# Moving the sample V sums behind the gates and twelve row additions into the second decode of a decoder-layer kernel

## The chip, the cores and the metric

The kernel runs on one core of one Trainium2 chip. The metric is device time in microseconds of one execution. The program is written engine by engine, with explicit semaphores, so each engine runs its own instruction list in order and waits where the text says so.

## The reference

One layer of a hybrid decoder runs for a prompt of 1024 tokens and for 8 sample tokens. After the mixer comes a product-key expert layer (PEER): each token scores 2 x 128 keys for each of 8 heads, keeps the 16 best pairs, and so picks 8 x 16 = 128 of 16384 experts. Only this layer matters here:

```python
q = (x @ w_query).reshape(T, PEER_HEADS, 2, PEER_HALF)
s = jnp.einsum('thpd,hpkd->thpk', q, sub_keys)
s1, i1 = lax.top_k(s[:, :, 0], PEER_TOPK)
s2, i2 = lax.top_k(s[:, :, 1], PEER_TOPK)
...
e_idx = jnp.take_along_axis(cand_i, top_pos, axis=-1)
gate = jax.nn.softmax(top_s, axis=-1)
...
a = jax.nn.gelu(jnp.einsum('thkd,td->thk', u_tab[eb], xb), approximate=False)
return jnp.einsum('thk,thkd->td', (gb * a), v_tab[eb])
```

The result is added to the residual, normalised, and written out.

## The kernel before

The prompt is cut in eight tiles of 128 tokens. Tiles 0 to 5 (768 tokens) are multiplied with all 128 blocks of 128 experts' U rows ("jobs"). For tiles 0 to 3 the V side is dense too: a matrix of gates is built, and 64 pairs of blocks are multiplied. Tiles 6 and 7 and the 8 samples are done by fetching: GpSimd's indirect DMA fetches, for one pick column, the 128 rows of a table that 128 tokens picked (128 x 1024 float, 512 KB), VectorE makes the dot product with U rows, and later adds the V rows, weighted, to `yt` (tile 6 and 7). Tiles 4 and 5 have dense U and fetched V rows. Their activations are read back one by one ("picks", 256 small indirect DMAs).

The work behind the mixer goes in blocks. At a block's end every engine waits for all the others.

- First key stage and first decode: queries, scores and top-16 of tiles 6 and 7 and the samples, beside the first jobs.
- Second key stage (about 950 to 1905 us): 108 jobs on TensorE. VectorE makes the low part of each job's U block (`u_low`, L1280), searches the top-16 (`Search`), makes 264 dot products (`dot`, L1922) and then adds the first `K2_ADDS` = 168 fetched V rows (`add`, L1929). `jobs(x)` spreads them over the `fill` slots of the search. Rows go through a ring of eight. At the end GpSimd fetches 8 more rows, one per sample (128 picks each). TensorE multiplies them with `wd` (weights, 8 columns; L1871), and VectorE adds the result to `ys` (L1967).
- Second decode (1905 to 1974 us): turns top-16 positions into expert numbers and gates. VectorE makes sixteen one-hot products for each of six tiles (L1580). TensorE turns four of them (L1515, L1519) and ScalarE copies these (L1534). Six more jobs run beside it.
- Gates (1974 to 2176 us): 24 jobs on 512 tokens, one-hot matmuls (L2048), ScalarE's copies, stores of 4 MB to `gate_scratch`. GpSimd issues 144 picks (L2004).
- The tail of the gate block (2176 to 2244 us): the last six jobs, and `TAIL` = 24 more fetched rows added by VectorE (L2132). SyncE waits for the last gate store (`saved`) before it loads the first two pairs of the down stage and stores the last jobs' activations (L1266). ScalarE's last copies (L1336) wait for earlier stores.
- Down stage (2244 us to the end): 64 pairs of blocks. VectorE makes the gated weights (`wf`, L2325) and the low parts (L2330, L2334), and adds fetched rows (L2347) by the schedule `due`: `KEPT` = 64 rows of tile 7 over pairs 1 to 16, and 256 rows of tiles 4 and 5 over pairs 16 to 62. GpSimd issues the rows (L2204) through a ring of eight. After each of them, from row 8 on, it issues two thirds of a pick (L2195), until the last 112 picks are out.

```python
FROM = [1, 16, 62]
DONE = [0, KEPT, NADD]
...
while c < min(NG2, PICKS + (n - RING + 1) * 2 // 3):
    pick(c)
```

Of the kernel before, what the change touches and what calls it, by code (L numbers as in the profile page):

```python
# [11 lines left out]
F32R = mybir.dt.float32r  # L12
U32 = mybir.dt.uint32
# [3 lines left out]
ALU = mybir.AluOpType  # L17
ACT = mybir.ActivationFunctionType
AX = mybir.AxisListType

P = 128
# [29 lines left out]
G0 = E_K1 + E_D1 + E_K2 + E_D2  # L51
K2_ADDS = 168
PICKS = 144
TAIL = 24
FULL, LATER, EARLY = range(3)
# [12 lines left out]
def rows(t):  # L68

    return P if t < NC else NS  # L70
# [143 lines left out]
def mixer_stages(nc, A, O, own, up, sb, ps, sem, keep, expire, ident, x2_dram, hs_dram, twin, late, first_query):  # L214
# [817 lines left out]
    old = expire()  # L1032
    hn_hi = sb(up, "hn_hi", [P, ND, T], F32R, side="right")
    with nc.sbuf_tensor("hn_lo_r", [P, ND, T], F32R, side="right") as hn_lo:
# [183 lines left out]
    old[1].close()  # L1218
    return hn_hi, hn_lo, hn_low32


def up_phase(nc, A, own, sb, ps, sem, ident, hn, x2_dram, hs_dram, g_dram, a_dram, a_late, ysb, yt, cols, idx, wt, gate_tok, picked, av, late,
             picks_dram, first_query, old):


    hn_hi, hn_lo, hn_low32 = hn
    ys = ysb[:NS, :]
# [5 lines left out]
    tok = sb(own, "tok", [P, GV - GT])  # L1233
    e3s = sb(own, "e3s", [P, 3, NS])
    pu = [ps(own, f"u_p{g}") for g in range(2)]
    u_in = [sem(f"u_in{i}") for i in range(3)]
# [232 lines left out]

    def decode(both, name, E0, E1, tiles, by_pe, by_tok, area):  # L1470

# [3 lines left out]
        with ExitStack() as st, nc.Block() as block:  # L1475
            K8 = PH * TOPK
            W = n * K8
            area = sb(st, name + "area", [P, 8 * W + VD]) if area is None else area
            ident_b = sb(st, name + "ident", [P, P], BF16)
# [9 lines left out]
            NP3 = sum(rows(t) for t in by_pe)  # L1489
            e3T = sb(st, name + "e3T", [P, 3, NP3])  # L1490
            idx_f = sb(st, name + "idxf", [P, 2 * NG2 + NS])
# [4 lines left out]
            PET = len(by_pe)  # L1496
            AHEAD = 2

            @block.sync
# [24 lines left out]
            @block.scalar  # L1524
            def _(act):
                nc.scalar.activation(ident_b[:, :], ident[:, :], ACT.Copy).then_inc(ident_done, 1)
                act.wait_ge(diff_done, 1)
                nc.scalar.activation(se[:, :, :, :], se[:, :, :, :], ACT.Exp).then_inc(exp_done, 1)
                for e in range(E0, E0 + AHEAD):
                    tile_out(act, e)  # L1530
                for i, t in enumerate(by_pe):
                    b, r = i % 2, rows(t)
                    act.wait_ge(t_done, i + 1)
                    nc.scalar.activation(e3T[:, :, i * P:i * P + r],  # L1534
                                         pt[b][:, 0:3 * P].rearrange("p (q n) -> p q n", q=3)[:, :, 0:r],
                                         ACT.Copy).then_inc(t_out, 1)
                    tile_out(act, E0 + AHEAD + i)
                for e in range(E0 + AHEAD + PET, E1):
                    tile_out(act, e)

            @block.vector
            def _(dve):
                v = nc.vector
                ch = Chain(dve, chain)
                if NC in tiles:
# [15 lines left out]
                a, b = ab[:, :, 0, :], ab[:, :, 1, :]  # L1561
                ch.link(v.tensor_copy(ab[:, :, :, :].rearrange("p t i k -> p (t i k)"),
                                      ab_u[:, :, :, :].rearrange("p t i k -> p (t i k)")))
                ch.link(v.tensor_scalar(a, a, -1.0, 0.0, ALU.add, ALU.max))
# [179 lines left out]
    with ExitStack() as both:  # L1744
# [4 lines left out]
        with ExitStack() as st, nc.Block() as block:  # L1749
# [13 lines left out]
            dots = sb(st, "s_dots", [P, NU])  # L1763
            wd = sb(st, "s_wd", [P, NS, NS])
            pq = [ps(st, f"s2_q{i}") for i in range(2)]
# [71 lines left out]
            def _(pe):  # L1837
# [20 lines left out]
                for s in range(NSEC):  # L1858
                    n = FIRST_U[s + 1] - FIRST_U[s]
                    for i, e in enumerate(range(FIRST_U[s], FIRST_U[s + 1])):  # L1860
# [4 lines left out]
                        tile_products(pe, e)  # L1865
                pe.wait_ge(wd_done, 1)
                pe.wait_ge(q_out, 2 * PH + 2 * NSEC)
# [35 lines left out]
            def _(dve):  # L1903
# [59 lines left out]
                se.ch.wait(se.ch.n)  # L1963
                dve.wait_ge(y_done, 1)
                dve.wait_ge(x_in, 16)
                for i in range(2):
                    v.tensor_tensor(ys[:, i * 512:(i + 1) * 512], pq[i][:NS, :], ys[:, i * 512:(i + 1) * 512],  # L1967
                                    ALU.add).then_inc(y_out, 1)
# [3 lines left out]
        decode((ti, tops, posn, None), "d2_", G0 - E_D2, G0, range(0, TG), list(range(TV)), list(range(TV, TG)), late)  # L1972


    g_late = late[:, :].rearrange("p (a b) -> p a b", b=SUB)
    with ExitStack() as st, nc.Block() as block:
# [20 lines left out]
        @block.gpsimd  # L1997
        def _(pool):

            acts = a_late.rearrange("e p (t o) -> (e p t) o", o=1)  # L2000
            for p in range(2):
                pool.wait_ge(l_out[p], 16 * (G0 // 2))
            for c in range(PICKS):
                nc.gpsimd.indirect_dma_start(  # L2004
                    out=picked[:, c:c + 1], out_offset=None, in_=acts,
                    in_offset=bass.IndirectOffsetOnAxis(ap=cols[:, NG2 + c:NG2 + c + 1].bitcast(U32), axis=0)
                ).then_inc(act_in[c // SUB], 16)
            pool.wait_ge(saved[0], 16 * NJ + 16)
            for n in range(TAIL):
                if n >= RING:  # L2010
                    pool.wait_ge(tail_done, n - RING + 1)
                c = K2_ADDS + n
# [82 lines left out]
        def _(dve):  # L2095
# [29 lines left out]
            for x, e in enumerate(range(R0 + 1, NJOB)):  # L2125
                u_low(dve, nc.vector, e, e)
                for n in range(TAIL * x // (NJOB - R0 - 1), TAIL * (x + 1) // (NJOB - R0 - 1)):
                    dve.wait_ge(tail_in[n % RING], 16 * (n // RING) + 16)
                    if n:
                        dve.wait_ge(tail_done, n)  # L2130
                    y, c = yt[:, (K2_ADDS + n) // NK, :], K2_ADDS + n
                    v.scalar_tensor_tensor(y, tail_ring[:, n % RING, :], wt[:, c:c + 1], y, ALU.mult,  # L2132
                                           ALU.add).then_inc(tail_done, 1)
# [4 lines left out]
def down_phase(nc, A, O, own, sb, ps, sem, x2_dram, g_dram, a_dram, a_late, ys, yt, cols, idx, wt, picked, late):  # L2138
# [6 lines left out]
    NQ = NP // SLOTS  # L2145
    KEPT = NG - K2_ADDS - TAIL
    NADD = KEPT + NG2
# [340 lines left out]
```

## Time and profile before

| what | us |
|---|---|
| median of three runs | 3060.39 (3058.54 to 3060.48) |
| the profiled execution's own time | 3057.8 |
| its span, first to last instruction | 3056.0 |
| TensorE busy | 2816.9 (92%) |
| VectorE busy | 2402.7 (79%) |
| ScalarE busy | 850.5 (28%) |
| GpSimd busy | 1334.7 (44%) |
| mean HBM traffic | 260 GB/s over the span |

Busy shares are means over stages that have different limits. A stage's own limit is found by its windows and waits, and so the rows below are read by stage.

### The profile page before, as it was taken

What the parts mean: (1) busy time and instruction counts of PE and PEld (TensorE: products, weight loads), DVE (VectorE), ACT (ScalarE), POOL (GpSimd) and SP (SyncE); (2) the same over time, 40 slices, a digit from 0 to 9 for tenths busy, and PEclk for the clock granted to TensorE, in tenths of its full rate; (3) what the DMA queues carried; (4) which work ended last, traced back from release to release, by engine and by line L of the source; (5) the groups of instructions that cost most, each with busy time, mean ns of one, the idle gap of its engine ahead of it and who ended that gap; (6) DMA issues with size and microseconds to landing.
All of it is one profiled execution on the core that took longest, in us unless ns stands there. A gap on an engine that the chain in (4) does not pass through costs nothing. (4 is left out here: it accounts for less than half of the span.)

```text
span 3056.0 us, 42913 instructions
## 1 busy us (share of the span) xinstructions
PE 2816.9 (92%) x15144; PEld 2442.0 (80%) x15144; DVE 2402.7 (79%) x5125; ACT 850.5 (28%) x1272; POOL 1334.7 (44%) x1088
## 2 busy tenths in 40 slices
PE   6999999988999999999999999899869988899997
PEld 4777777667998999999999997788658767677776
DVE  5676555543668989889779997999769888899998
ACT  4223333222321222222222222155322222222223
POOL 0000000000213656666446664177757687765551
PEclk9999999989999999999999999999989999999999
DMA  4111111123427999999889997279999999999994
GB/s 174 43 43 43 43 56 43 71 77 123 146 85 272 360 344 383 369 363 384 326 306 356 367 359 264 80 220 270 320 365 400 399 399 390 366 399 407 407 407 191
DMA packets 359877, 795.99 MB, mean 260 GB/s; under 512 B 34408, under 2 KB 165996, under 8 KB 357536
## 3 DMA queue, kind: packets, MB, share of 16 engines
q0 software_dynamic: 124832, 424.38, 36.4%
q1 hardware_dynamic: 168048, 331.75, 29.9%
q10 hardware_dynamic: 66832, 37.78, 4.2%
q8 instruction: 88, 1.44, 0.2%
q14 instruction: 77, 0.63, 0.1%
HBM read 695.62 MB, written 98.18 MB: 260 GB/s over the span
## 5 line engine op out<-in xcount | busy, mean ns | idle before, releaser
L1286 PE MATMUL u_p<-hn_hi,u_hi 128*128 128x384 f32 (+2 forms) x1856 | 626.9, 338 | 56.6 <-DVE u_lo L1280 30.7
L1287 PE MATMUL u_p<-hn_lo_r,u_hi 128*128 128x384 f32 (+2 forms) x1856 | 620.5, 334 | 0.0
L1288 PE MATMUL u_p<-hn_hi,u_lo 128*128 128x384 f32 (+2 forms) x1856 | 620.4, 334 | 0.0
L1791 POOL DMA_INDIRECT s_ring<-in_peer_u,row_idx x264 | 341.4, 1293 | 279.2 <-DVE s_dots L1922 152.3
L2249 PE MATMUL y_p<-v_hi,w_hi 128*128 128x512 f32 x1024 | 329.0, 403 | 89.5 <-DVE w_lo L2334 89.5
L1286 PEld LDWEIGHTS u_p<-hn_hi,u_hi 128*128 128x128 f32 x1856 | 352.7, 190 | 69.1 <-DVE u_lo L1280 35.6
L2204 POOL DMA_INDIRECT y_ring<-in_peer_v,late_cols x256 | 316.6, 1237 | 167.6 <-DVE y_late L2347 99.9
L2347 DVE SCALAR_TENSOR_TENSOR y_late<-y_ring,late_cols,y_late 128x1024 f32<-128x1024 f32 x256 | 329.1, 1286 | 52.1 <-DMA y_ring<-in_peer_v,late_cols 32.7
L1288 PEld LDWEIGHTS u_p<-hn_hi,u_lo 128*128 128x128 f32 x1856 | 352.7, 190 | 2.5
L1287 PEld LDWEIGHTS u_p<-hn_lo_r,u_hi 128*128 128x128 f32 x1856 | 352.7, 190 | 2.4
L1922 DVE CUSTOM_DVE_ANT_0 s_ring<-s_ring,yt 128x1024 f32<-128x1024 f32 x260 | 318.2, 1224 | 31.2 <-DVE s_dots L1922 2.2
L2251 PE MATMUL y_p<-v_lo,w_hi 128*128 128x512 f32 x1024 | 322.2, 396 | 0.0
L2254 PE MATMUL y_p<-v_hi,w_lo 128*128 128x512 f32 x1024 | 321.6, 396 | 0.0
L2249 PEld LDWEIGHTS y_p<-v_hi,w_hi 128*128 128x128 f32 x1024 | 194.3, 193 | 145.7 <-DVE w_lo L2334 83.0
L1791 POOL DMA_INDIRECT s_ring<-in_peer_v,row_idx x176 | 224.7, 1277 | 147.0 <-DVE yt L1929 100.9
L1329 ACT ACTIVATE act_tile<-u_p 128x384 f32<-128x384 f32 x196 | 95.9, 491 | 637.2 <-PE u_p L1288 618.8
L424 PE MATMUL pp<-late_r,xn_hi 128*128 128x512 f32 x512 | 221.4, 432 | 18.2 <-DMA ident<-in_ident 12.5
L2251 PEld LDWEIGHTS y_p<-v_lo,w_hi 128*128 128x128 f32 x1024 | 196.9, 192 | 42.5
L2254 PEld LDWEIGHTS y_p<-v_hi,w_lo 128*128 128x128 f32 x1024 | 196.4, 192 | 42.1
L1929 DVE SCALAR_TENSOR_TENSOR yt<-s_ring,row_weight,yt 128x1024 f32<-128x1024 f32 x168 | 215.5, 1283 | 14.9 <-DVE yt L1929 0.9
L2004 POOL DMA_INDIRECT late_cols<-late_act_scratch,late_cols x144 | 158.7, 1102 | 139.6 <-POOLq L1475 96.0
L425 PE MATMUL pp<-late_r,xn_hi 128*128 128x512 f32 x512 | 206.9, 404 | 0.0
(409 smaller groups left out, 5198.0 us busy)
## 6 DMA issues: line engine op xcount, KB each, us to landing
u_raw<-in_peer_ut SPq DMA_DIRECT2D x106, 512.0 KB, 7.0
act_scratch<-act_tile SPq DMA_DIRECT2D x128, 256.0 KB, 5.9
late<-in_peer_v SPq DMA_DIRECT2D x32, 1024.0 KB, 9.3
down_raw<-in_peer_v SPq DMA_DIRECT2D x32, 1024.0 KB, 9.3
hn_lo<-in_peer_ut SPq DMA_DIRECT2D x48, 512.0 KB
wp_raw<-in_w_heads SPq DMA_DIRECT2D x64, 256.0 KB, 3.5
late<-in_w_query SPq DMA_DIRECT2D x16, 1024.0 KB, 5.8
late_act_scratch<-act_tile SPq DMA_DIRECT2D x128, 128.0 KB, 6.6
```

The costliest lines, as they stand in the source:

```text
L424: mm(dst, xh[:, k, tok], wh[:, k, :], start=(k == 0), stop=False)
L1286: mm(b, uh[:, r % 3, k, :], hn_hi[:, k, t], start=(k == 0), stop=False)
L1287: mm(b, uh[:, r % 3, k, :], hn_lo[:, k, t], start=False, stop=False)
L1288: last = mm(b, ul[:, r % 3, k, :], hn_hi[:, k, t], start=False, stop=(k == ND - 1))
L1791: nc.gpsimd.indirect_dma_start(out=ring[:, s, :], out_offset=None, in_=src, in_offset=bass.IndirectOffsetOnAxis(ap=idx[:, column:column + ...
L1922: v.tensor_tensor_reduce(row, row, h, 1.0, 0.0, ALU.mult, ALU.add, dots[:, c:c + 1]).then_inc(dot_done, 1)
L1929: v.scalar_tensor_tensor(y, ring[:, n % RING, :], wt[:, n:n + 1], y, ALU.mult, ALU.add).then_inc(add_done, 1)
L2204: nc.gpsimd.indirect_dma_start(out=ring[:, n % RING, :], out_offset=None, in_=A["peer_v"], in_offset=bass.IndirectOffsetOnAxis(ap=at, axis ...
L2249: mm(py[t][i][:, :], wh[:, s, e, tok], vh[:, s, e, i * 512:(i + 1) * 512], start=a, stop=False)
L2251: mm(py[t][i][:, :], wh[:, s, e, tok], vl[:, s, e, i * 512:(i + 1) * 512], start=False, stop=False)
L2254: done = mm(py[t][i][:, :], wl[:, s, e, tok], vh[:, s, e, i * 512:(i + 1) * 512], start=False, stop=z)
L2347: v.scalar_tensor_tensor(into, ring[:, k % RING, :], weight, into, ALU.mult, ALU.add).then_inc(add_done, 1)
```

## The change

The 8 sample rows, their 16 matmuls and the addition to `ys` leave the end of the second key stage. They are put into the tail of the gate block: GpSimd fetches the 8 rows when the first half of the ring's memory is free, TensorE multiplies them after the first of the last six jobs, and GpSimd waits for that (`y_done`) before it fetches the tail's rows. VectorE adds the sums to `ys` after its third `u_low` there. The key stage adds 176 fetched rows in place of 168, and the tail adds 16 in place of 24.

Twelve more rows, which the down stage added, are added in the second decode: GpSimd fetches them through a ring of four, ScalarE multiplies each by its weight (two behind each of the six jobs), and GpSimd adds it to `yt` with `tensor_tensor`. `KEPT` so falls from 64 to 52. To make room, `ab_u` lies in columns of `hn_hi` that are no longer needed, `e3T` lies in the decode's area, and `wd` is kept longer.

```diff
-K2_ADDS = 168
+K2_ADDS = 176
-TAIL = 24
+MIDDLE = 12
+RING2 = 4
+TAIL = 16
...
-            ab_u = sb(st, name + "abu", [P, n, 2, K8], U32)
+            ab_u = hn_high32[:, 0:n, DENSE:SEQ].bitcast(U32).rearrange("p t (i k) -> p t i k", i=2)
...
+                for n in range(RING2):
+                    fetch(n)
+                for n in range(added):
+                    y = yt[:, (K2_ADDS + n) // NK, :]
+                    pool.wait_ge(weighted, n + 1)
+                    nc.gpsimd.tensor_tensor(y, y, fetched[:, n % RING2, :], ALU.add).then_inc(fetched_done, 1)
+                    pool.wait_ge(fetched_done, n + 1)
+                    fetch(n + RING2)
...
+                def weigh(e):
+                    for n in range(added * (e - E0) // (E1 - E0), added * (e - E0 + 1) // (E1 - E0)):
+                        row, c = fetched[:, n % RING2, :], K2_ADDS + n
+                        act.wait_ge(fetched_in[n % RING2], 16 * (n // RING2) + 16)
+                        nc.scalar.activation(row, row, ACT.Copy, scale=wt[:, c:c + 1]).then_inc(weighted, 1)
...
                 for e in range(E0 + AHEAD + PET, E1):
                     tile_out(act, e)
+                    weigh(e)
...
-                for n in range(NS):
-                    pool.wait_ge(add_done, K2_ADDS - RING + n + 1)
-                    gather(NDOT + K2_ADDS + n, A["peer_v"], NG + n)
...
-                for n in range(NS):
-                    pe.wait_ge(row_in[n], 16 * ((NDOT + K2_ADDS) // RING + 1))
-                    for i in range(2):
-                        last = nc.tensor.matmul(pq[i][:NS, :], wd[:, n, :], ring[:, n, i * 512:(i + 1) * 512],
-                                                start=(n == 0), stop=(n == NS - 1))
-                last.then_inc(y_done, 1)
...
             pool.wait_ge(saved[0], 16 * NJ + 16)
+            for n in range(NS):
+                nc.gpsimd.indirect_dma_start(
+                    out=tail_ring[:, n, :], out_offset=None, in_=A["peer_v"],
+                    in_offset=bass.IndirectOffsetOnAxis(ap=idx[:, NG + n:NG + n + 1], axis=0)).then_inc(tail_in[n], 16)
+            pool.wait_ge(y_done, 1)
             for n in range(TAIL):
...
-            for e in range(R0, NJOB):
+            tile_products(pe, R0)
+            pe.wait_ge(wd_done, 1)
+            pe.wait_ge(bank_out, 2 * NSTEP * NSUB + 4)
+            for n in range(NS):
+                pe.wait_ge(tail_in[n], 16)
+                for i in range(2):
+                    last = nc.tensor.matmul(pg[i][:NS, :], wd[:, n, :], tail_ring[:, n, i * 512:(i + 1) * 512],
+                                            start=(n == 0), stop=(n == NS - 1))
+            last.then_inc(y_done, 1)
+            for e in range(R0 + 1, NJOB):
                 tile_products(pe, e)
...
                 u_low(dve, nc.vector, e, e)
+                if x == 2:
+                    dve.wait_ge(y_done, 1)
+                    dve.wait_ge(x_in, 16)
+                    for i in range(2):
+                        v.tensor_tensor(ys[:, i * 512:(i + 1) * 512], pg[i][:NS, :], ys[:, i * 512:(i + 1) * 512],
+                                        ALU.add).then_inc(y_out, 1)
...
-    KEPT = NG - K2_ADDS - TAIL
+    KEPT = NG - K2_ADDS - MIDDLE - TAIL
```

## Rows read from the trace of the kernel before

**Rows 1.** Windows: busy us of each engine by stretch, granted clock, DMA share, GB/s.

```profile
core 0: us, PE busy (x) PEld busy (x) DVE busy (x) ACT busy (x) POOL busy (x), PEclk, DMA share, GB/s
1541.00:1880.00 339.00, 322.83 (x1899) 319.45 (x1897) 317.15 (x660) 77.11 (x119) 215.20 (x168) 0.98 0.97 357
1906.00:1974.00 68.00, 59.33 (x418) 58.08 (x417) 62.13 (x140) 16.50 (x25) 0.00 (x0) 0.96 0.26 82
2176.00:2244.00 68.00, 39.55 (x150) 30.49 (x148) 36.40 (x29) 8.90 (x12) 28.82 (x26) 0.79 0.95 348
2262.00:2430.00 168.00, 163.09 (x708) 134.47 (x707) 146.96 (x138) 45.55 (x45) 124.89 (x103) 0.98 1.03 400
2430.00:2700.00 270.00, 237.28 (x974) 190.38 (x973) 234.50 (x212) 62.11 (x62) 214.82 (x182) 0.94 1.01 386
2700.00:3010.00 310.00, 283.64 (x1205) 226.67 (x1206) 293.89 (x266) 78.93 (x81) 171.94 (x139) 0.99 1.02 400
```

**Rows 2.** Timeline, end of second key stage: start, us, instruction [idle before, releaser].

```profile
1879.76 1.21 DVE L1280 TENSOR_TENSOR u_lo<-u_raw,u_hi 128x1024 fp32r<-128x1024 f32 x1
...
1889.64 13.90 PE L1871 MATMUL s_q<-s_ring,s_wd 128*8 128x512 f32 x32
...
1903.63 1.28 DVE L1967 TENSOR_TENSOR ys<-s_q,ys 8x512 f32<-8x512 f32 x2 [19.07 <-issue]
1905.23 0.96 DVE L1550 TENSOR_TENSOR late<-tops 128x768 f32<-128x768 f32 x1 [0.33 <-PEq L1749]
```

**Rows 3.** Waits of VectorE, 1541 to 1890: us in total, times, longest.

```profile
DVE u_lo L1280 <- ACT u_hi L1275: 6.6, 3, 3.4
```

**Rows 4.** Timeline in the first key stage, where GpSimd makes two-input subtractions.

```profile
857.07 2.29 DVE L1385 TENSOR_TENSOR late_r<-late,late_r 128x2048 fp32r<-128x2048 f32 x1 [4.73 <-ACT late_r L1381]
858.06 3.55 POOL L1280 TENSOR_TENSOR u_lo<-late_cols,u_hi 128x1024 fp32r<-128x1024 f32 x1 [11.66 <-ACT u_hi L1275]
879.79 2.35 POOL L1280 TENSOR_TENSOR u_lo<-u_raw,u_hi 128x1024 fp32r<-128x1024 f32 x1 [2.84 <-ACT u_hi L1275]
```

**Rows 5.** Timeline of the second decode.

```profile
1918.39 5.45 DVE L1580 SCALAR_TENSOR_TENSOR d_oh<-late 128x256 bf16<-128x256 f32 x16
...
1969.85 0.49 ACT L1329 ACTIVATE act_tile<-u_p 128x384 f32<-128x384 f32 x1 [3.71 <-PE u_p L1288]
...
1973.67 0.43 DVE L1631 CAST gate_parts<-late 128x512 f16<-128x512 f32 x1
```

**Rows 6.** Waits of VectorE, 1905 to 1975.

```profile
DVE d_oh L1580 <- PE d_t L1519: 4.9, 3, 3.7
```

**Rows 7.** Groups by line: one ScalarE copy of 128 x 1024.

```profile
L2277 ACT ACTIVATE v_hi<-late 128x1024 fp32r<-128x1024 f32 x64 | 64.3, 1052 | 92.9 <-PE y_p L2254 76.7 <-DMA late<-in_peer_v 15.2 <-DVE y_ss L2315 0.9
```

**Rows 8.** Timeline of the gate block's tail.

```profile
2187.65 1.28 DVE L2132 SCALAR_TENSOR_TENSOR yt<-gbuf,row_weight,yt 128x1024 f32<-128x1024 f32 x1 [9.58 <-DMA gbuf<-in_peer_v,row_idx]
...
2219.76 6.83 DVE L2132 SCALAR_TENSOR_TENSOR yt<-gbuf,row_weight,yt 128x1024 f32<-128x1024 f32 x5
...
2228.59 0.39 SPq L134 DMA_DIRECT2D late<-in_peer_v  x1
2232.18 12.06 SPq L1266 DMA_DIRECT2D act_scratch<-act_tile  x4
...
2242.66 1.23 ACT L1336 ACTIVATE act_tile<-u_p 128x512 f32<-128x512 f32 x2 [32.40 <-DMA act_scratch<-act_tile]
```

**Rows 9.** Waits of TensorE, 2262 to 2430 (pairs 2 to 16 of the down stage).

```profile
PE y_p L2249 <- DVE w_lo L2334: 4.9, 1, 4.9
```

**Rows 10.** GpSimd's groups, 2430 to 2700: busy us, mean ns, idle before them.

```profile
L2204 POOL DMA_INDIRECT y_ring<-in_peer_v,late_cols x111 | 136.5, 1230 | 33.8 <-issue 30.8 <-DVE y_late L2347 3.1
L2195 POOL DMA_INDIRECT late_cols<-late_act_scratch,late_cols x71 | 79.7, 1122 | 21.6 <-issue 21.6
```

**Rows 11.** Timeline, a pair with five row additions, from `wf` to the next.

```profile
2930.53 1.29 DVE L2325 TENSOR_TENSOR wf<-down_raw 128x512 f32<-128x512 f32 x2
...
2941.92 1.28 DVE L2325 TENSOR_TENSOR wf<-late 128x512 f32<-128x512 f32 x2
```

More of the change, by code:

```diff
@@ L1032, in mixer_stages @@
     old = expire()
-    hn_hi = sb(up, "hn_hi", [P, ND, T], F32R, side="right")
+    with nc.sbuf_tensor("hn_hi_r", [P, ND, T], F32R, side="right") as hn_hi:
+        pass
+    hn_high32 = sb(up, "hn_hi", [P, ND, T], side="right")
     with nc.sbuf_tensor("hn_lo_r", [P, ND, T], F32R, side="right") as hn_lo:
@@ L1218, in mixer_stages @@
     old[1].close()
-    return hn_hi, hn_lo, hn_low32
+    return hn_hi, hn_lo, hn_high32, hn_low32
 def up_phase(nc, A, own, sb, ps, sem, ident, hn, x2_dram, hs_dram, g_dram, a_dram, a_late, ysb, yt, cols, idx, wt, gate_tok, picked, av, late,
              picks_dram, first_query, old):
-    hn_hi, hn_lo, hn_low32 = hn
+    hn_hi, hn_lo, hn_high32, hn_low32 = hn
     ys = ysb[:NS, :]
@@ L1234, in up_phase @@
     e3s = sb(own, "e3s", [P, 3, NS])
+    wd = sb(own, "s_wd", [P, NS, NS])
     pu = [ps(own, f"u_p{g}") for g in range(2)]
@@ L1468, in run, with decode @@
                 ch.mark(v.max_index(place(q)[:, 8:16], best(q)[:, 8:16], crest[:r, q, :]))
-    def decode(both, name, E0, E1, tiles, by_pe, by_tok, area):
+    def decode(both, name, E0, E1, tiles, by_pe, by_tok, area, added=0):
         ti, tops, posn, turned = both
@@ L1477, in decode @@
             W = n * K8
-            area = sb(st, name + "area", [P, 8 * W + VD]) if area is None else area
+            NP3 = sum(rows(t) for t in by_pe)
+            area = sb(st, name + "area", [P, 8 * W + VD + 3 * NP3]) if area is None else area
             ident_b = sb(st, name + "ident", [P, P], BF16)
@@ L1488, in decode @@
             e_tok = sb(st, name + "e_tok", [P, len(by_tok), 2, NK])
-            NP3 = sum(rows(t) for t in by_pe)
-            e3T = sb(st, name + "e3T", [P, 3, NP3])
+            e3T = area[:, 8 * W + VD:8 * W + VD + 3 * NP3].rearrange("p (q n) -> p q n", q=3)
             idx_f = sb(st, name + "idxf", [P, 2 * NG2 + NS])
@@ L1497, in decode, with _, fetch @@
             AHEAD = 2
+            fetched = sb(st, name + "rows", [P, RING2, D]) if added else None
+            fetched_in = [sem(f"{name}row_in{i}") for i in range(RING2)]
+            weighted, fetched_done = sem(name + "weighted"), sem(name + "added")
+            @block.gpsimd
+            def _(pool):
+                def fetch(n):
+                    if n >= added:
+                        return
+                    c = K2_ADDS + n
+                    nc.gpsimd.indirect_dma_start(
+                        out=fetched[:, n % RING2, :], out_offset=None, in_=A["peer_v"],
+                        in_offset=bass.IndirectOffsetOnAxis(ap=idx[:, c:c + 1], axis=0)
+                    ).then_inc(fetched_in[n % RING2], 16)
+                for n in range(RING2):
[6 more added lines that the diff above has]
+                    fetch(n + RING2)
             @block.sync
@@ L1537, in _ @@
                     tile_out(act, E0 + AHEAD + i)
+                    weigh(E0 + AHEAD + i)
                 for e in range(E0 + AHEAD + PET, E1):
                     tile_out(act, e)
+                    weigh(e)
             @block.vector
@@ L1561, in _ @@
                 a, b = ab[:, :, 0, :], ab[:, :, 1, :]
-                ch.link(v.tensor_copy(ab[:, :, :, :].rearrange("p t i k -> p (t i k)"),
-                                      ab_u[:, :, :, :].rearrange("p t i k -> p (t i k)")))
+                ch.link(v.tensor_copy(ab[:, :, :, :].rearrange("p t i k -> p t (i k)"),
+                                      ab_u[:, :, :, :].rearrange("p t i k -> p t (i k)")))
                 ch.link(v.tensor_scalar(a, a, -1.0, 0.0, ALU.add, ALU.max))
@@ L1763, in up_phase @@
             dots = sb(st, "s_dots", [P, NU])
-            wd = sb(st, "s_wd", [P, NS, NS])
             pq = [ps(st, f"s2_q{i}") for i in range(2)]
@@ L1865, in _ @@
                         tile_products(pe, e)
-                pe.wait_ge(wd_done, 1)
-                pe.wait_ge(q_out, 2 * PH + 2 * NSEC)
-                for n in range(NS):
-                    pe.wait_ge(row_in[n], 16 * ((NDOT + K2_ADDS) // RING + 1))
-                    for i in range(2):
-                        last = nc.tensor.matmul(pq[i][:NS, :], wd[:, n, :], ring[:, n, i * 512:(i + 1) * 512],
-                                                start=(n == 0), stop=(n == NS - 1))
-                last.then_inc(y_done, 1)
             @block.scalar
@@ L1963, in _ @@
                 se.ch.wait(se.ch.n)
[L1964 to L1968, printed above, removed]
         eb = sb(own, "e_half", [P, 2, VD], F16, side="right")
         gp = sb(own, "gate_parts", [P, 2, VD], F16, side="right")
-        decode((ti, tops, posn, None), "d2_", G0 - E_D2, G0, range(0, TG), list(range(TV)), list(range(TV, TG)), late)
+        decode((ti, tops, posn, None), "d2_", G0 - E_D2, G0, range(0, TG), list(range(TV)), list(range(TV, TG)), late, MIDDLE)
     g_late = late[:, :].rearrange("p (a b) -> p a b", b=SUB)
@@ L2008, in _ @@
             pool.wait_ge(saved[0], 16 * NJ + 16)
+            for n in range(NS):
+                nc.gpsimd.indirect_dma_start(
+                    out=tail_ring[:, n, :], out_offset=None, in_=A["peer_v"],
+                    in_offset=bass.IndirectOffsetOnAxis(ap=idx[:, NG + n:NG + n + 1], axis=0)).then_inc(tail_in[n], 16)
+            pool.wait_ge(y_done, 1)
             for n in range(TAIL):
@@ L2011, in _ @@
                     pool.wait_ge(tail_done, n - RING + 1)
-                c = K2_ADDS + n
+                c = K2_ADDS + MIDDLE + n
                 nc.gpsimd.indirect_dma_start(
@@ L2126, in _ @@
                 u_low(dve, nc.vector, e, e)
+                if x == 2:
[4 more added lines that the diff above has]
+                                        ALU.add).then_inc(y_out, 1)
                 for n in range(TAIL * x // (NJOB - R0 - 1), TAIL * (x + 1) // (NJOB - R0 - 1)):
-                    dve.wait_ge(tail_in[n % RING], 16 * (n // RING) + 16)
+                    dve.wait_ge(tail_in[n % RING], 16 * (n // RING) + 32)
                     if n:
                         dve.wait_ge(tail_done, n)
-                    y, c = yt[:, (K2_ADDS + n) // NK, :], K2_ADDS + n
+                    c = K2_ADDS + MIDDLE + n
+                    y = yt[:, c // NK, :]
                     v.scalar_tensor_tensor(y, tail_ring[:, n % RING, :], wt[:, c:c + 1], y, ALU.mult,
```

## The prediction

> **What bounds the kernel now.** I read the windows by stage first, then the waits and the timeline of each stage that the change touches. The whole-span shares tell little: TensorE is the busiest, but each stage has its own limit.
>
> In the second half of the second key stage VectorE is busy 317 of 339 us and waits only 6.6 us for the high parts of U blocks; the rest is gaps of semaphores [rows 1, 3]. VectorE sets the pace there. At the end of the stage the reader is to see a queue in a row: the last `u_low` ends at 1880.97, TensorE's last job runs until 1889.6, then 13.9 us of sample matmuls, then VectorE's addition, which idled 19.07 us before it, and the decode starts at 1905.23 [rows 2]. In the decode VectorE is busy 62 of 68 us, and its waits for TensorE's turned tiles come to 4.9 us [rows 1, 6]. In the gate block's tail no compute engine is busy for more than 58% [rows 1]. VectorE's row additions end at 2226.6, but SyncE gets past the gate store only at 2228.6, its stores are out at 2244.2, and ScalarE's last two copies had idled 32.4 us for such a store [rows 8]. That queue sets the tail's end. In the down stage, pairs 2 to 16 are TensorE's: 163 of 168 us, with one stall of 4.9 us [rows 1, 9]. From 2430 to 2700 it is GpSimd that is full: 136.5 + 79.7 us busy and 33.8 + 21.6 us of issue gaps make 271.6 us in 270 [rows 10]. Behind that, when the picks are out, it is VectorE (294 of 310 us) [rows 1].
>
> **Key stage.** One more row addition costs its pitch, (6.83 - 1.28) / 4 = 1.39 us [rows 8], so eight cost 11.1 us. They are spread over a stretch in which VectorE hardly idles. The first of them can fall into its 6.6 us of waits, so I take 9 us of them as seen (bounds 4.5, all the waits used up, and 11.1). Removed from the end are 13.9 us of matmuls and the addition. The job before them ends at 1889.6 + 9 = 1898.6; ScalarE's last copy, SyncE's stores and the block's end take some 1.9 us more, an estimate from the 1.6 us between 1903.63 and 1905.23. The decode starts at 1900.5 in place of 1905.2: -4.7 us (-9.2 to -2.6). The eight sample fetches that leave GpSimd's queue are replaced by eight ordinary ones, so its DMA load stays.
>
> **Decode.** ScalarE gets 12 multiplications at 1.05 us or a little more [rows 7]; it is busy 16.5 of 68 us [rows 1], so they hide. GpSimd was idle; per row it now has an addition and a fetch. The nearest row is its own two-input subtraction of the same shape: 2.35 us alone. With VectorE in a two-input operation it took 3.55 us: VectorE's ended at 859.36, GpSimd's at 861.61, 2.25 us later, so it had waited and then run at its own length [rows 4]. The two don't share, they exclude each other. No row shows VectorE coming second. Bounds: it pays nothing, or the whole 2.35 us each time. Its work here is nearly all two-input (96 of L1580, the `u_low`s), back to back [rows 5], so a GpSimd addition almost always meets one. I take the whole price, for the exclusion in the row is complete. Followed through the order, two additions per job hold VectorE up by 4.7 us; TensorE's lead and VectorE's 4.9 us of waits take the first of it, and then one-hots come late for TensorE and TensorE for ScalarE. So 12 x 2.35 = 28.2, less 4.9: +23.3 us (bounds 0 and 28.2).
>
> The Trainium skill (SBUF — State Buffer, Who interferes with whom) says that an operation of VectorE with two SBUF inputs and a reading GpSimd operation use one read interface, that whoever starts first has it for the whole instruction, and that the other blocks fully. By that rule the decode costs the +23.3 us taken above; if it held only when GpSimd comes second, it would cost the +3.7 us of the next paragraph. The trace agrees in the one direction that it shows, 3.55 against 2.35 us.
>
> If VectorE pays nothing, a smaller end remains: the last two rows are weighed only after the last job's copy, which ended at 1970.3 [rows 5]. Two multiplications overlap two additions: 1970.3 + 1.05 + 2 x 2.35 + some 1.3 for the fetch's place between = 1977.4 against VectorE's 1974.1, +3.3; the block's end makes it about +3.7 us. The strided `ab_u`, `e3T` and `wd` cost nothing if the casts keep their rate; at worst some 2 us in both decodes, as one such instruction takes 0.96 us for 768 elements [rows 2].
>
> **Tail.** The fetched bytes are the same (8 + 16 rows for 24), but the 16 now start behind `y_done`. The first row lands at 2187.65; 16 matmuls take 13.9 us, and TensorE has idled some 5 us before, in a stretch whose granted clock averages 0.79 [rows 1, 2, 8], so I take `y_done` at 2203.5. VectorE had waited 9.58 us for the first row, under the old load [rows 8]; I take some 8 us from `y_done` to the first of the new ones, so VectorE's chain starts near 2211.8 in place of 2187.65. It is 16 x 1.39 + 4 x 1.2 + 1.3 = 28 us long and ends near 2240, against 2226.6 before. This is the late chain; the cover is the old store queue up to 2244.2. What is queued behind the wait: `u_low` of the third job, and by it SyncE's last U load, then the pair loads; the gate store, with fewer rows beside it, is through by then. The last `u_low` ends near 2234, TensorE needs until 2241, the last copy and store 2242.5, where the old stores were out at 2244.2: -2 us (-3 to +10.5).
>
> **Down stage.** Twelve additions, 16.7 us of VectorE and 6.3 MB, leave pairs 1 to 16, which are TensorE's. What can be won is the stall, -4.9 us (0 to -4.9). But picks are tied to row numbers: 12 fewer rows there leave 8 picks for the full stretch behind. There 12 more rows at 1.53 and 8 picks at 1.42 us take 29.7 us [rows 10]; VectorE would pass 12 rows in 26.3 (5.57 rows per pair; 11.4 us with five [rows 11], 11.4 + 0.57 x 1.39 = 12.2 with 5.57). That is +3.5 us (0 to +11.4), and together -1.4 us.
>
> **Sum:** -4.7 + 23.3 - 2 - 1.4 = +15.2 us on the profiled execution's 3057.8, 3073.0. The median of the runs lies 2.6 above that execution, so on it: 3075.
>
> **Rivals.** The first: VectorE isn't held up (not slower): GpSimd then only finds gaps or yields. For it: no row shows VectorE second. Against it: the exclusion in [rows 4]. Then -4.7 + 3.7 - 2 - 1.4 = -4.4, 3056. The kernel isn't slower from the point where the decode grows by less than 8.1 us.
> The second: the down stage gives the rows back in full: 12 x 1.39 = 16.7 us in place of 1.4. For it: VectorE and DMA are near their limits there (147 of 168 us; 400 GB/s). Against it: TensorE's 163 of 168. With the decode's loss 3060; without it 3041.
> The third: the sample matmuls run at half clock: 13.9 becomes 27.8 us if TensorE stays at 1.2 GHz after its idle stretch. `y_done` then comes 12 us later, and the cover is gone: the tail costs +10.5. With the decode's loss 3088.
>
> **How the numbers follow.** The forecast (decode's loss, small gain below) has 0.60, its own range is 3065 to 3086. The first rival has 0.18, the second 0.17 (0.07 with the loss, 0.10 without it), the third 0.05. A measurement of this kernel tells about 0.2% (6.1 us) from no change. Slower: forecast and third rival, 0.65. Same: 3056 and 3060 lie within 6.1 us of 3060.39, 0.15 + 0.07 = 0.22. Faster: the second rival without the loss, 0.10, and the lower end of the first, 0.03. The range runs from 3053 to 3090: it leaves out 3041 and some of the ends.
>
> **What the profile would show.** The decode's start near 1900 and its length near 92 us in place of 69. One-hots of L1580 with gaps of some 2.35 us, or single ones that long, beside each GpSimd addition. The gate block's tail near 67 us; its additions starting near 2212 plus the shift. In the down stage, pairs 2 to 16 with TensorE as full as before and the stretch shorter by no more than the stall, and GpSimd full some 12 rows longer. Wrong, if GpSimd's additions and L1580 overlap with neither longer, or if pairs 2 to 16 get shorter with the rows.

## The result, and the profile after

Ten runs of the changed kernel have a median of 3070.77 us (3060.95 to 3083.9), beside 3060.2 of the kernel before (3055.47 to 3070.03, ten runs of the same session). The ratio is 1.0038, with a 95% interval of 1.0022 to 1.0054: slower by 6.7 to 16.5 us, where 3075 (3053 to 3090) was forecast. The profiled execution took 3079.67 us, its span is 3077.9 us; 22 us over the profile before is more than the medians say. Single executions scatter ahead of the change: the first decode begins between 894.5 and 913.4 us over all profiled kernels of this study, with the same work up to there. In these two it begins at 904.8 us before and 908.1 after, but at the key stage's first row addition they are level (1546.2 and 1546.4), so the 22 us arise behind it. Lengths of stages are compared here, not spans.

The windows of the changed kernel, which answer to [rows 1]: second half of the key stage, decode, tail, pairs 0 to 2, pairs 2 to 16, the stretch until the picks are out, and what follows it. The columns are those of [rows 1].

```profile
1550.20:1885.30 335.10, 312.13 (x1824) 308.75 (x1823) 317.60 (x635) 73.95 (x113) 215.81 (x167) 0.97 0.98 362
1900.80:1995.30 94.50, 62.83 (x420) 61.44 (x420) 92.48 (x142) 29.61 (x38) 63.03 (x25) 0.83 0.40 128
...
2197.20:2264.00 66.80, 52.76 (x179) 31.76 (x177) 27.25 (x24) 8.09 (x11) 24.34 (x24) 0.92 0.97 353
2264.00:2279.40 15.40, 10.51 (x37) 8.51 (x38) 13.18 (x14) 5.91 (x6) 12.14 (x9) 0.69 1.00 379
2279.40:2433.60 154.20, 154.20 (x682) 127.69 (x681) 127.54 (x121) 41.45 (x42) 107.90 (x82) 1.00 1.03 400
2433.60:2739.00 305.40, 263.63 (x1088) 211.89 (x1088) 256.18 (x233) 68.74 (x68) 244.72 (x197) 0.94 0.97 364
2739.00:3038.00 299.00, 275.21 (x1158) 219.94 (x1157) 282.63 (x257) 77.92 (x80) 163.82 (x133) 0.98 0.99 391
```

The decode is the long one: VectorE counts as busy for 92.5 of 94.5 us, with almost the work that took 62 before [rows 1]. Pairs 2 to 16 went the other way: TensorE is busy without a gap, at full clock.

VectorE's timeline of the decode, which answers to [rows 5]:

```profile
1912.93 3.33 DVE L1285 TENSOR_TENSOR u_lo<-u_raw,u_hi 128x1024 fp32r<-128x1024 f32 x1
1916.18 8.29 DVE L1619 SCALAR_TENSOR_TENSOR d_oh<-late 128x256 bf16<-128x256 f32 x16
...
1927.87 10.55 DVE L1619 SCALAR_TENSOR_TENSOR d_oh<-late 128x256 bf16<-128x256 f32 x16
...
1939.48 5.45 DVE L1619 SCALAR_TENSOR_TENSOR d_oh<-late 128x256 bf16<-128x256 f32 x16
...
1957.96 6.83 DVE L1636 TENSOR_TENSOR d_oh<-d_oh 128x2048 bf16<-128x2048 bf16 x3
...
1965.17 3.07 DVE L1641 COPY late_cols<-late 128x128 f32<-128x128 f32 x1
...
1969.30 17.51 DVE L1619 SCALAR_TENSOR_TENSOR d_oh<-late 128x256 bf16<-128x256 f32 x16
1986.84 2.41 DVE L1636 TENSOR_TENSOR d_oh<-d_oh 128x2048 bf16<-128x2048 bf16 x3
...
1989.63 0.22 DVE L1641 COPY late_cols<-late 128x128 f32<-128x128 f32 x1
```

GpSimd's, of the same stretch:

```profile
1912.83 2.35 POOL L1524 TENSOR_TENSOR yt<-yt,d_rows 128x1024 f32<-128x1024 f32 x1 [5.27 <-ACT d_rows L1563]
...
1939.45 20.73 POOL L1524 TENSOR_TENSOR yt<-yt,d_rows 128x1024 f32<-128x1024 f32 x1 [2.55 <-ACT d_rows L1563]
1960.45 1.63 POOL L1514 DMA_INDIRECT d_rows<-in_peer_v,row_idx  x1 [0.27 <-POOL yt L1524]
...
1974.04 9.80 POOL L1524 TENSOR_TENSOR yt<-yt,d_rows 128x1024 f32<-128x1024 f32 x4
```

The reader is to see the two exclude each other. GpSimd's first addition starts at 1912.83, 0.10 us ahead of VectorE's `u_lo`, which then takes 3.33 us in place of its usual 1.22. This is the direction that no row of before showed. Sixteen one-hots take 5.45 us alone; with GpSimd's additions among them they take 8.29 (one addition), 10.55 (two) and 17.51 (five). A copy of 0.22 us takes 3.07, and three `L1636` operations, 2.41 us alone, take 6.83. Added up, the lengthened operations of VectorE are 29.4 us longer, 2.45 us for each of the twelve additions; less the 4.9 us of waits that it had before [rows 6] that is 24.5 us, and the decode grew by 24.3. From 1939.45 it is GpSimd that stands: its addition lasts 20.73 us, while VectorE's operations follow one another at their normal lengths.

The tail's timeline of the changed kernel, which answers to [rows 8]: the sample matmuls, GpSimd's resumption, VectorE's first addition, SyncE's stores, ScalarE's last copies, the first instruction of the down stage.

```profile
2207.64 13.88 PE L2090 MATMUL g_p<-gbuf,s_wd 128*8 128x512 f32 x28 [2.55 <-DMA gbuf<-in_peer_v,row_idx]
...
2221.79 0.95 POOL L2040 DMA_INDIRECT gbuf<-in_peer_v,row_idx  x1 [14.86 <-PE g_p L2090]
...
2228.18 4.08 DVE L2175 SCALAR_TENSOR_TENSOR yt<-gbuf,row_weight,yt 128x1024 f32<-128x1024 f32 x3 [29.70 <-DMA gbuf<-in_peer_v,row_idx]
...
2242.63 20.86 SPq L1271 DMA_DIRECT2D act_scratch<-act_tile  x4
...
2261.93 1.21 ACT L1341 ACTIVATE act_tile<-u_p 128x512 f32<-128x512 f32 x2 [13.76 <-DMA act_scratch<-act_tile]
2263.98 0.07 DVE L2358 MEMSET y_ss<- 128x9 f32 x1 [5.18 <-PEq L1998]
```

### The profile page after: what moved, and what is told of

Same layout as the page of the kernel before. It is cut to its first block and busy times, and to the rows that moved or that the text cites. A ratio compares the mean times of both kernels' runs of the same rounds, so it can differ in the third digit from the quotient of the medians.

```text
span 3077.9 us, 42918 instructions
## 1 busy us (share of the span) xinstructions
PE 2826.1 (92%) x15144; PEld 2450.3 (80%) x15144; DVE 2416.7 (79%) x5113; ACT 861.6 (28%) x1284; POOL 1400.1 (45%) x1100
## 5 line engine op out<-in xcount | busy, mean ns | idle before, releaser
L1291 PE MATMUL u_p<-hn_hi_r,u_hi 128*128 128x384 f32 (+2 forms) x1856 | 629.0, 339 | 56.2 <-DVE u_lo L1285 33.6
L1293 PE MATMUL u_p<-hn_hi_r,u_lo 128*128 128x384 f32 (+2 forms) x1856 | 622.1, 335 | 0.0
L1291 PEld LDWEIGHTS u_p<-hn_hi_r,u_hi 128*128 128x128 f32 x1856 | 354.3, 191 | 68.6 <-DVE u_lo L1285 38.8
L1293 PEld LDWEIGHTS u_p<-hn_hi_r,u_lo 128*128 128x128 f32 x1856 | 354.2, 191 | 2.4
L1956 DVE SCALAR_TENSOR_TENSOR yt<-s_ring,row_weight,yt 128x1024 f32<-128x1024 f32 x176 | 225.9, 1284 | 15.1
```

The lines of the kernel that those rows point to most:

```text
L1291: mm(b, uh[:, r % 3, k, :], hn_hi[:, k, t], start=(k == 0), stop=False)
L1293: last = mm(b, ul[:, r % 3, k, :], hn_hi[:, k, t], start=False, stop=(k == ND - 1))
L1956: v.scalar_tensor_tensor(y, ring[:, n % RING, :], wt[:, n:n + 1], y, ALU.mult, ALU.add).then_inc(add_done, 1)
```

## The experiments

Stage lengths (us) of the profiled execution of each kernel. The decode runs from VectorE's first instruction in it to its first one-hot product in the gate block, the tail from GpSimd's first fetch there to VectorE's first instruction in the down stage. Pair 16 begins with VectorE's first `wf` of it, and "behind pair 16" runs from there to the end. Picks out: from the start of the down stage to the start of the last pick. Ratios are those of the runs to the kernel before on the same chip, five rounds each. Expectations in us take the kernel before at 3060; on the chip of e1 to e4 it took 3053.3, so these are compared by their difference.

| kernel | rows left below | ratio, 95% interval | decode | tail | pairs 0 to 16 | behind pair 16 | picks out |
|---|---|---|---|---|---|---|---|
| before | 64 | | 70.2 | 66.8 | 180.1 | 631.2 | 444.7 |
| changed | 52 | 1.0038 (1.0022 to 1.0054) | 94.4 | 66.8 | 169.6 | 644.3 | 475.1 |
| e1 samples alone | 64 | 0.9987 (0.9972 to 1.0002) | 70.3 | 67.3 | 180.4 | 631.9 | 445.6 |
| e2 decode rows alone | 52 | 1.0058 (1.0045 to 1.0071) | 95.0 | 67.2 | 170.0 | 638.2 | 468.6 |
| e3 narrow | 52 | 0.9971 (0.9955 to 0.9988) | 71.8 | 66.8 | 169.7 | 638.2 | 468.6 |
| e4 rows left out | 52 | 0.9952 (0.9935 to 0.9970) | 70.4 | 66.3 | 169.8 | 634.1 | 464.5 |
| e5 VectorE adds | 52 | 0.9992 (0.9973 to 1.0011) | 80.7 | 67.3 | 169.4 | 636.3 | 465.8 |
| e6 picks in tail | 64 | 0.9978 (0.9963 to 0.9994) | 70.4 | 68.6 | 178.8 | 625.9 | 362.8 |
| e7 picks, four rows | 60 | 0.9959 (0.9941 to 0.9976) | 73.0 | 74.5 | 175.3 | 625.6 | 370.2 |
| e8 change and picks | 52 | 1.0028 (1.0012 to 1.0043) | 94.5 | 68.5 | 168.9 | 628.1 | 383.5 |
| e9 fewer picks behind | 60 | 0.9970 (0.9952 to 0.9988) | 71.9 | 70.0 | 175.4 | 627.8 | 406.6 |

**One half of the change at a time.** e1 moves the samples and adds no row in the decode (its 12 rows stay in the down stage):

```diff
-MIDDLE = 12
+MIDDLE = 0
```

> The sample sums are moved, but no rows are added in the second decode (64 rows stay with the down stage). Theory (the move wins what the key stage loses in waiting, and the port costs the rest): the second decode starts near 1901 and keeps its 69 us, the gate block's tail stays at 66 to 67 us, the down stage at some 811 us: 4 to 5 us faster than before, about 3056. Rival (the new wait behind the gates is dear and only hidden by other things): the tail grows by 8 us or more, and the time is 3063 or above.

e2 does the other half: the samples stay at the key stage's end (not printed here: the matmuls and the addition to `ys` go back there too, and the tail gets its old form).

```diff
-K2_ADDS = 176
+K2_ADDS = 168
-TAIL = 16
+TAIL = 24
...
+                for n in range(NS):
+                    pool.wait_ge(add_done, K2_ADDS - RING + n + 1)
+                    gather(NDOT + K2_ADDS + n, A["peer_v"], NG + n)
...
```

> The sample sums stay at the key stage's end; the twelve rows are weighed by ScalarE and added by GpSimd in the second decode (168, 12, 24 and 52 rows). Theory: the decode takes 93 us in place of 69, the down stage gives back 0 to 5 us: 20 to 27 us slower than before, 3080 to 3087. Rival (the down stage gives back twelve rows in full, 16.7 us, and what lengthened the changed kernel lies elsewhere): 3060 to 3068.

The decode's 24 us come with the rows alone (70.2 against 95.0). e2 is 17.7 us slower than before (13.7 to 21.7): less than the 20 to 27 expected, but overlapping, and clear of its rival (0 to 8). In all nine kernels with the samples moved (changed, e1, e3 to e9) the stretch of the key stage's additions is 8.9 to 9.1 us longer and the time from the last addition to the decode 13.7 us shorter than before (15.6 us in place of 29.3). That is the forecast -4.7; e1's ratio, -4.0 us (-8.6 to +0.6), fits it, but alone is not told apart from no change.

**What in the rows costs the decode.** e3 lets GpSimd add 64 of the 1024 columns; fetches, weighing and every wait stay. e4 adds the twelve rows nowhere.

```diff
-                    nc.gpsimd.tensor_tensor(y, y, fetched[:, n % RING2, :], ALU.add).then_inc(fetched_done, 1)
+                    nc.gpsimd.tensor_tensor(y[:, 0:64], y[:, 0:64], fetched[:, n % RING2, 0:64], ALU.add).then_inc(fetched_done, 1)
```

> As the changed kernel, but each of GpSimd's twelve additions covers 64 of the 1024 columns (the other columns of these rows are left out of the sum); fetches, weighing, ring and waits are all there. Theory (VectorE pays the length of GpSimd's additions through the shared read port): the additions take under 0.6 us, the decode falls from 93 to 69 to 76 us, and the time to 3053 to 3062. Rival (the ring, the fetches or the weighing lengthen the decode): it stays above 85 us and the time above 3066.

```diff
-        decode((ti, tops, posn, None), "d2_", G0 - E_D2, G0, range(0, TG), list(range(TV)), list(range(TV, TG)), late, MIDDLE)
+        decode((ti, tops, posn, None), "d2_", G0 - E_D2, G0, range(0, TG), list(range(TV)), list(range(TV, TG)), late, 0)
```

> As the changed kernel, but the twelve rows are added nowhere (they are missing from the result): the price of the decode is gone and what the down stage gives back remains. Theory (TensorE's pairs 2 to 16 hide these rows): the down stage takes 806 to 815 us, against 811 before, and the time is 3051 to 3060. Rival (it gives them back in full): the down stage takes 794 to 797 us and the time is 3038 to 3043.

With narrow additions the decode is 71.8 us long, without rows 70.4. So of the 24 us between the changed kernel and e4, 22.6 go with the width of GpSimd's addition; fetches, DMA traffic and ScalarE's weighing together are at most 1.5. The groups of VectorE's one-hots, first in e3, then in the changed kernel:

```profile
L1619 DVE SCALAR_TENSOR_TENSOR d_oh<-late 128x256 bf16<-128x256 f32 x96 | 33.9, 431 | 5.3 <-PE d_t L1548 5.3
```

```profile
L1619 DVE SCALAR_TENSOR_TENSOR d_oh<-late 128x256 bf16<-128x256 f32 x96 | 52.7, 623 | 0.0
```

The 5.3 us of waits that e3 still has are used up in the changed kernel, as the forecast took them to be. By their ratios both kernels are faster than expected: e3 is 8.9 us below the kernel before (3.7 to 13.7; 7 below to 2 above was expected), e4 14.7 below (9.2 to 19.8; the theory said 0 to 9, the rival 17 to 22). e4's down stage took 803.9 us, 8.0 less than the mean of before and e1, between its theory (806 to 815) and its rival (794 to 797): the rows give back more there than the forecast's stall and less than their full price. Where, the part on the prediction shows.

**The same rows on VectorE.** e5 weighs and adds the twelve rows on VectorE, behind its `u_low`; GpSimd only fetches.

```diff
-                    nc.gpsimd.tensor_tensor(y, y, fetched[:, n % RING2, :], ALU.add).then_inc(fetched_done, 1)
...
+                    for m in range(added * i // len(ORDER), added * (i + 1) // len(ORDER)):
+                        y, c = yt[:, (K2_ADDS + m) // NK, :], K2_ADDS + m
...
+                        v.scalar_tensor_tensor(y, fetched[:, m % RING2, :], wt[:, c:c + 1], y, ALU.mult,
+                                               ALU.add).then_inc(fetched_done, 1)
```

> The changed kernel, but in the second decode VectorE weighs and adds the twelve rows itself, one scalar_tensor_tensor each behind its u_low; GpSimd only fetches, ScalarE weighs nothing. Theory (the decode's loss is what GpSimd's additions take from VectorE at about 2.35 us each): the same rows cost 1.39 us each, 16.7, less the 4.9 us of VectorE's waits, so the decode lasts some 82 us (70 before, 94.5 changed) and the kernel is some 12 us faster than the changed one, about as fast as the kernel before (ratio 0.995 to 1.003). Rival (the fetches and the DMA traffic in the decode hold it up, whoever adds): the decode stays at 90 us or more and the ratio is 1.003 or above.

Two groups of VectorE in e5's decode:

```profile
L1613 DVE SCALAR_TENSOR_TENSOR d_oh<-late 128x256 bf16<-128x256 f32 x96 | 32.7, 421 | 0.0
L1643 DVE SCALAR_TENSOR_TENSOR yt<-d_rows,row_weight,yt 128x1024 f32<-128x1024 f32 x12 | 15.4, 1282 | 0.7
```

The decode takes 80.7 us (82 expected). A row costs VectorE 1.28 us if it adds it and some 2.4 us of standing if GpSimd does ((17.51 - 5.45) / 5 in the last group): the idle engine's help is dearer than the work. By the ratios e5 is 14 us (0.0046 of 3060) below the changed kernel, and not told apart from the one before.

**Where the rows' worth went in the down stage.** e6 leaves all 64 rows there, moves the samples, and uses the wait for `y_done`, in which GpSimd idled 14.86 us, and the time behind the tail's rows for 22 picks.

```diff
-PICKS = 144
-MIDDLE = 12
+PICKS_AHEAD, PICKS_BESIDE, PICKS = 144, 154, 166
+MIDDLE = 0
...
+            for c in range(PICKS_AHEAD, PICKS_BESIDE):
+                pick(c)
             pool.wait_ge(y_done, 1)
...
+            for c in range(PICKS_BESIDE, PICKS):
+                pick(c)
```

> The sample sums moved and no row in the decode (64 rows stay in the down stage), and 22 picks more are issued in the gate block's tail, where GpSimd idles: ten of them between the sample fetches and the wait for y_done, twelve behind the tail's rows. Theory (behind pair 16 GpSimd is full and sets the pace until the picks are out): 22 picks at 1.42 us are 31 us less for GpSimd there; it is out of picks some 45 us earlier after the start of the down stage (about 400 in place of 444.7), and for each of the 6 pairs that VectorE then paces alone some 1.6 us are won: 8 to 12 us in the down stage. With -4.7 of the key stage 0.994 to 0.997. Rival (GpSimd only follows VectorE's ring there, or the tail pays for the picks): the down stage stays within 3 us of 811 or the tail grows by as much, 0.998 to 1.001.

e8 is the changed kernel with the same 22 picks:

```diff
-PICKS = 144
+PICKS_AHEAD, PICKS_BESIDE, PICKS = 144, 154, 166
...
```

> The changed kernel with its twelve rows added by GpSimd in the decode, and 22 picks more issued in the gate block's tail. Theory (the twelve rows were won in pairs 1 to 16 and partly lost behind, where GpSimd is full): the decode stays at 94 to 95 us, pairs 0 to 16 at some 169.5 us, the stretch behind gets 8 to 12 us shorter than in the changed kernel; ratio to the kernel before 0.999 to 1.002. Rival (what is lost behind pair 16 is VectorE's own work or memory, not GpSimd's): the stretch behind stays as in the changed kernel, 1.003 to 1.006.

Against the changed kernel the picks take 16.2 us off the stretch behind pair 16 in e8, and 10.1 against the mean of the five kernels with 52 rows (638.2). In e6 they take off 5.7 (631.55, the mean of before and e1, to 625.87) and 7.1 from the whole down stage, less than the 8 to 12 expected, though the picks were out 82 us earlier and not 45. Six pairs fewer ran beside a full GpSimd, but such a pair is 13.5 us long against 12.4 behind it (270.4 / 20 and 321.6 / 26, pairs 16 to 36 and 36 to 62 of the kernel before): 1.1 us apiece, and not 1.6. e6's ratio, 0.9978, is above the 0.994 to 0.997 expected and overlaps it, and its rival (0.998 to 1.001) isn't excluded by it. VectorE's waits for fetched rows, 2433.6 to 2739 us of the changed kernel and 2434 to 2710 us of e8:

```profile
DVE y_late L2390 <- DMA y_ring<-in_peer_v,late_cols: 41.1, 29, 3.6
```

```profile
DVE y_late L2397 <- DMA y_ring<-in_peer_v,late_cols: 24.5, 18, 3.4
```

So VectorE waits less for rows when GpSimd has fewer picks, and e8's rival (the stretch stays as it was) is out. A pick is both an instruction of GpSimd and a small DMA, and e8 takes away the two together. That it is GpSimd's time that counts is read from its groups between pair 16 and the last pick, first in e4, then in the changed kernel:

```profile
L2247 POOL DMA_INDIRECT y_ring<-in_peer_v,late_cols x118 | 144.6, 1225 | 36.6 <-issue 32.6 <-DVE y_late L2390 4.0
L2238 POOL DMA_INDIRECT late_cols<-late_act_scratch,late_cols x80 | 91.1, 1138 | 24.4 <-issue 24.4
```

```profile
L2247 POOL DMA_INDIRECT y_ring<-in_peer_v,late_cols x118 | 148.4, 1257 | 36.6 <-issue 33.2 <-DVE y_late L2390 3.4
L2238 POOL DMA_INDIRECT late_cols<-late_act_scratch,late_cols x80 | 97.7, 1221 | 24.4 <-issue 24.4
```

In all five kernels with 52 rows and no moved picks the instructions there are the same 118 and 80, GpSimd waits for VectorE for only 3.4 to 4.6 us, and the stretch behind pair 16 is the longer, the longer GpSimd is busy with them: 235.7 us in e4, 237.0 in e5, 239.4 in e2, 239.5 in e3 and 246.1 in the changed kernel, beside 634.1, 636.3, 638.2, 638.2 and 644.3. Why the same instructions take longer in one kernel than in another isn't shown.

e8's ratio, 1.0028 (1.0012 to 1.0043), lies above the 0.999 to 1.002 expected, and overlaps it. The tail pays 1.8 us for the picks in e6: GpSimd's last one ends at 2222.7, and the down stage begins 5.6 us later.

**A version below both.** e7 has e6's picks, and four rows in the decode, added by VectorE as in e5 (below, against e6); e9 leaves ten of the twelve picks behind the tail's rows to the down stage.

```diff
-MIDDLE = 0
+MIDDLE = 4
```

> As the kernel with 22 picks in the tail, and four rows are added in the decode by VectorE (60 rows stay in the down stage). Theory: four additions are 5.6 us in the decode, of which its 4.9 us of waits hide most, so it lasts 70 to 73 us; four rows less before pair 16 give about a third of the 10.4 us that twelve gave, 3 us. Some 2 us faster than with the picks alone, 0.993 to 0.997. Rival (VectorE's waits in the decode hide nothing, since they lie ahead of its additions): decode 76 us, no faster than with the picks alone.

```diff
-PICKS_AHEAD, PICKS_BESIDE, PICKS = 144, 154, 166
+PICKS_AHEAD, PICKS_BESIDE, PICKS = 144, 154, 156
```

> As the kernel with four rows added by VectorE and picks in the tail, but two picks instead of twelve stand behind the tail's rows. There GpSimd's last pick ended at 2236.1 and the block ended 5.4 us behind it, at 2241.5; the tail lasted 74.4 us in place of 66.8. Theory (the picks behind the rows, and what GpSimd has to finish behind the last of them, hold the block's end): the tail falls to 66 to 68 us; ten picks more in the down stage, of which each took some 0.26 us off it (5.7 us for 22), cost 2 to 3 us there. Some 4 us faster than with twelve, 0.993 to 0.996. Rival (the tail was long because its rows landed late, VectorE's chain ending at 2232.7): the tail stays at 72 us or more.

e7 is faster than both kernels: 3042.92 us beside 3053.7 of the kernel before on its chip, 0.9959 (0.9941 to 0.9976), as expected; its interval overlaps e6's, so a gain over e6 isn't shown. Four rows cost the decode 2.8 us and took 5.0 off pairs 0 to 16 (180.3, the mean of before and e1, to 175.3). The eight more of e5 cost the decode another 7.7 and took 5.9 off: beyond the few that VectorE's waits hide, a row costs there no less than it gives below. e7's tail is 7.7 us longer than that of before. e9 settles that only in part: 70.0 us lies between its two theories, since its rows landed late too (VectorE waited for twelve of the sixteen, in the changed kernel for four). Its picks cost 2.2 us below, as expected; its ratio, 0.9970, is above the 0.993 to 0.996 expected, overlaps it, and isn't told apart from e7's.

## Why the prediction was right, point by point

The forecast's direction and its main mechanism (VectorE pays for GpSimd's additions) held. Three of its four terms were off by 1 to 2.5 us, and these nearly made up for one another; inside the down stage two terms of opposite sign were each about half of what was measured. That the sum came out so near is in part luck.

- **Key stage: -4.7, measured -4.6 in the changed kernel** (additions 329.77 to 338.84 us, the rest 29.30 to 15.59). "The first of them can fall into its 6.6 us of waits, so I take 9 us of them as seen" was 8.9 to 9.1.
- **Decode: +23.3, measured +24.3 (e2: +24.8).** "I take the whole price" is borne out by e3 and e4. The Trainium skill (SBUF — State Buffer, Who interferes with whom) says that whoever issues first holds the shared interface for a whole instruction and the other is blocked. The trace agrees in both directions (VectorE's `u_lo` 3.33 in place of 1.22 us, GpSimd's subtraction 3.55 in place of 2.35 [rows 4]); the addition of 20.73 us goes beyond it, for it stood through 50 instructions of VectorE and not through one. The first rival (VectorE isn't held up) is out. The sign that the forecast named, single one-hots longer by such an addition, is there: eight of them took 2.55 to 3.28 us in place of 0.41. The step that failed is the pattern: "two additions per job hold VectorE up by 4.7 us". GpSimd stood through three groups of one-hots, its rows piled up behind it, and five of them fell into the last group. The sum stayed, since each addition still has its 2.4 us of VectorE's time to pay.
- **Tail: -2, measured 0.0.** From the tail's start `y_done` comes at 24.3 us (forecast 25.6), the first addition at 31.0 (33.9), the last ends at 61.6 (62): the late chain ran as forecast. The cover was mis-sized: SyncE's four stores, behind the pair loads, spread over 20.86 us, where they had over 12.06 [rows 8]; ScalarE's last copies stood 13.76 us for the first of them, issued at 2242.63, to land at 2261.82, and 0.84 us behind these copies the tail ends, as it did before. The third rival (sample matmuls at half clock, 27.8 us) is out: 28 of the 32 took 13.88 us behind a wait of 2.55 us for a row, where the pace of [rows 2] makes 12.2. For the first 3.4 us of them the granted clock was 0.64 and for the next 4 us 0.88, so the rival came true for under 2 us, and `y_done` was no later than forecast.
- **Down stage: -1.4, measured -3.9** (mean of the five kernels with 52 rows and no moved picks, 807.9, against 811.8 of before and e1; the profiled execution of the changed kernel alone took 813.9). Both terms were too small. "What can be won is the stall, -4.9 us (0 to -4.9)": pairs 0 to 16 gave 10.6. Pairs 2 to 16 went from 162.62 to 154.05 us (means of two and of five kernels), so the forecast's own sign of being wrong, "if pairs 2 to 16 get shorter with the rows", came in part: by 8.6 us, more than the stall. Behind the stall of [rows 9] TensorE had run 5 us at a granted clock of 0.50, its lower level of 1.2 GHz, which is 2.5 us of work lost. And pairs 0 to 2, which the forecast left aside, gave 2.0 us (17.66 to 15.64). With the stall these make 9.4. In pairs 2 to 16 no more was left: TensorE is busy there for 154.20 of 154.20 us in the changed kernel, at a granted clock of 1.00. Three windows of the kernel before, around the stall:

```profile
2380.00:2387.00 7.00, 2.09 (x9) 1.43 (x8) 5.06 (x6) 1.06 (x1) 0.00 (x0) 0.90 1.03 399
2387.00:2392.00 5.00, 5.00 (x13) 3.84 (x13) 4.68 (x4) 2.01 (x2) 3.29 (x3) 0.50 1.02 401
2392.00:2400.00 8.00, 8.00 (x36) 6.61 (x35) 7.79 (x8) 1.06 (x1) 6.47 (x6) 0.97 1.04 400
```

- Behind pair 16, "+3.5 us" was +6.7 as a mean (+2.5 in e4, +12.8 in the changed kernel). "8 picks for the full stretch" was the right mechanism (e8). Its size was taken from the lengths of GpSimd's instructions before, 1.230 us a row and 1.122 a pick [rows 10]. With e4's 1.225 and 1.138 the full stretch grew by 30 us, where 29.7 were forecast, and the forecast loss is about right; with the changed kernel's 1.257 and 1.221 it grew by 41. So the term was mis-sized by the time of an issue, which isn't the same in all kernels.
- **The sum.** -4.6 + 24.5 - 0.6 + 0 - 3.9 = +15.4, beside +15.2 forecast (the decode is the mean of changed and e2; -0.6 is the gate block ahead of its tail, 202.6 to 201.9 us, which had no term); the runs say +11.6 (6.7 to 16.5). The second rival (rows given back in full, 16.7 us) is out as a net gain: pairs 0 to 16 gave 10.6 and the stretch behind took 6.7 of it. Where the runs' centre lies 4 us below the stages' sum, scatter of single profiled executions is the nearest reason, and it isn't shown.

## What to carry to other kernels

An idle GpSimd is no free adder beside a VectorE that works back to back on two SBUF inputs: here each of its additions cost VectorE 2.4 us where VectorE's own cost 1.28, so count such a transfer at the other engine's length. Work taken out of the down stage was worth most where it kept TensorE from a stall and from the lower clock behind it, and it was partly lost where a schedule tied other issues to it: look for what was paced by the moved work (here the picks, by row number) and move that first. Fill a wait that the change itself makes with what the next stage's fullest engine will need.

## What the runs showed of the hardware that was not expected

- GpSimd can stand for long behind VectorE. In the changed kernel one addition of 2.35 us took 20.73, beside 50 operations of VectorE that left no gap (three groups of 16 one-hots and two `u_lo`); it ended 2.2 us after `L1636` had begun, which was held up in turn. In e2 one took 20.48. Elsewhere in the same decode GpSimd came in between one-hots at once (2.46 us from 1929.11); what decides that isn't shown.
- A stall of 4.9 us of TensorE was followed by 5 us at a granted clock of 0.50 (1.2 GHz); in the changed kernel pairs 2 to 16 had no stall and a clock of 1.00.
- Where a pick was the last instruction of a block, the next stage began some 5.5 us after it: in e7 GpSimd's last pick ended at 2236.1, VectorE's and ScalarE's last instructions at 2232.8 and 2235.3, and the down stage began at 2241.5 (5.4 us; 5.6 in e6, 5.4 in e8). In e9, with its last pick at 2221.6, it began 0.8 us after ScalarE's last copy (2238.6 to 2239.5).
- The same kind of GpSimd instruction isn't equally long in all kernels: 118 fetches of a row took 1.19 us each in e5 and 1.26 in the changed kernel, 80 picks 1.14 in e4 and 1.22 in the changed kernel, and where GpSimd was full this moved the end by up to 10 us.
